# A PEER tile's weighted rows: from one VectorE instruction to ScalarE and GpSimd

### Which function is being tuned?

```python
def block(xb):                       # 128 tokens x 1024
    ...                              # top 16 of 128 + 128 keys in each of 8 heads -> eidx, g
    u = u_tab[eidx]                  # 128 tokens x 128 slots x 1024
    act = jax.nn.gelu(jnp.einsum("thkd,td->thk", u, xb))
    coef = g * act
    return jnp.einsum("thk,thkd->td", coef, v_tab[eidx])

x = x + mix(rmsnorm(x))              # gMLP and RG-LRU branches
x = x + peer(rmsnorm(x), ...)
```

### Which lines change?

The 32 odd slots below 64 of tile 0 no longer go by VectorE. ScalarE multiplies the v half of the ring row in place by the coefficient, right after it made the coefficient. GpSimd adds the result to `x`. In GpSimd's queue the add of a slot stands behind the third gather that follows the slot's place in the order, so between gathers; a ring row is free for the next gather when its add is done. The remaining slots, and all other tiles, stay as they were.

```diff
     t, k = divmod(s, SLOTS)
-    if t == 0:
-        return k < SLOTS // 2 and k % 2 == 1
-    return k >= SLOTS // 2 or (t == 2 and k % 5 in (1, 3))
+    return t > 0 and (k >= SLOTS // 2 or (t == 2 and k % 5 in (1, 3)))
+
+def by_pool(s):
+    return s < SLOTS // 2 and s % 2 == 1
+
+def by_pe(s):
+    return not by_vector(s) and not by_pool(s)
...
+def pool_order():
+    made, held = [], []
+    for item in ORDER:
+        if item[0] in ("dot", "udot"):
+            made.append(("whole" if item[0] == "dot" else "u", item[1]))
+            held = [(left - 1, add) for left, add in held]
+            while held and held[0][0] <= 0:
+                made.append(held.pop(0)[1])
+        if item[0] == "mix" and by_pool(item[1]):
+            held.append((3, ("add", item[1])))
+    return made + [add for _, add in held]
...
 def freed(eng, g):
...
             elif by_vector(s):
                 eng.wait_ge(vadds, ON_DVE[s])
+            elif by_pool(s):
+                eng.wait_ge(padds, ON_POOL[s])
             else:
                 eng.wait_ge(vdone, ON_PE[s])
...
+            def add_weighed(s):
+                x = xt[:, X_PLACE[SPARSE[s // SLOTS]]]
+                pool.wait_ge(weighed, ON_POOL[s])
+                if ON_POOL[s] > 1:
+                    pool.wait_ge(padds, ON_POOL[s] - 1)
+                nc.gpsimd.tensor_tensor(x, x, ring[:, PLACE["whole", s][0] // 2, D:2 * D], ALU.add).then_inc(padds, 1)
+
+            for item in POOL_ORDER:
+                if item[0] == "add":
+                    add_weighed(item[1])
+                else:
+                    gather(item)
...
             def gelu(s):
...
-                if not by_vector(s):
+                if by_pool(s):
+                    v_row = ring[:, PLACE["whole", s][0] // 2, D:2 * D]
+                    a.wait_ge(coefs, s + 1)
+                    A.activation(v_row, v_row, ACT.Copy, scale=coef[:, e:e + 1]).then_inc(weighed, 1)
+                if by_pe(s):
                     n = ON_PE[s]
...
             def take(t):
...
-                v.wait_ge(vadds, ON_DVE[SLOTS * (n + 1) - 1])
+                if n:
+                    v.wait_ge(vadds, ON_DVE[SLOTS * (n + 1) - 1])
+                else:
+                    v.wait_ge(padds, ON_POOL[SLOTS - 1])
```

More of the change, by code:

```diff
@@ L176, in by_vector @@
     t, k = divmod(s, SLOTS)
-    if t == 0:
-        return k < SLOTS // 2 and k % 2 == 1
-    return k >= SLOTS // 2 or (t == 2 and k % 5 in (1, 3))
+    return t > 0 and (k >= SLOTS // 2 or (t == 2 and k % 5 in (1, 3)))
[3 more added lines that the diff above has]
+    return not by_vector(s) and not by_pool(s)
 WHOLE = len(SPARSE) * SLOTS
-ON_PE = [sum(not by_vector(k) for k in range(s + 1)) for s in range(WHOLE)]
-ON_DVE = [s + 1 - ON_PE[s] for s in range(WHOLE)]
+ON_PE = [sum(by_pe(k) for k in range(s + 1)) for s in range(WHOLE)]
+ON_DVE = [sum(by_vector(k) for k in range(s + 1)) for s in range(WHOLE)]
+ON_POOL = [sum(by_pool(k) for k in range(s + 1)) for s in range(WHOLE)]
 GATHERS = [("whole" if item[0] == "dot" else "u", item[1]) for item in ORDER if item[0] in ("dot", "udot")]
+def pool_order():
[9 more added lines that the diff above has]
+    return made + [add for _, add in held]
+POOL_ORDER = pool_order()
 def ring_places():
@@ L432, in hybrid_layer @@
         vadds = sem("vadds")
+        weighed = sem("weighed")
+        padds = sem("padds")
         prep_step = sem("prep_step")
@@ L598, in _, with gather @@
                                         pattern=[[0, GROUPS], [1, P]], channel_multiplier=-1).then_inc(pool_set, 1)
-            for g in GATHERS:
+            def gather(g):
                 kind, s = g
@@ L1465, in weigh @@
             def weigh(s):
-                if by_vector(s):
+                if not by_pe(s):
                     return
@@ L1469, in weigh @@
                 first = k == 0
-                final = not any(not by_vector(o) for o in range(s + 1, s - k + SLOTS))
+                final = not any(by_pe(o) for o in range(s + 1, s - k + SLOTS))
                 if first and s:
```

### What does the profiler show before the change?

The page is one execution under the profiler, slowest core; times in us unless marked ns, Lnnn a source line. Parts: engine busy times, 40 slices in busy tenths (PEclk is TensorE's granted clock), DMA queues, the critical chain, the costliest instruction groups (busy, mean ns, idle before and its releaser), DMA issues.

```text
span 1842.6 us, 17478 instructions
## 1 busy us (share of the span) xinstructions
PE 1470.5 (80%) x4706; PEld 797.9 (43%) x4706; DVE 1464.2 (79%) x2979; ACT 635.5 (34%) x1935; POOL 783.0 (42%) x667
## 2 busy tenths in 40 slices
PE   6799796666666651976868999899998888999997
PEld 5485343433333210733745555333334555433332
DVE  1278788999998969769999989997667989766665
ACT  4335534222222221250037877221114667311111
POOL 2023233475776668748733334322222444422220
PEclk9899898887777785988979999999999888999999
DMA  9389999899999999999979989999998999999996
GB/s 353 144 325 409 373 353 375 317 376 381 399 379 394 365 409 371 392 344 366 406 277 331 344 313 350 418 417 417 417 417 335 362 351 370 400 417 417 417 417 250
DMA packets 146482, 675.78 MB, mean 367 GB/s; under 512 B 15216, under 2 KB 15472, under 8 KB 97232
## 3 DMA queue, kind: packets, MB, share of 16 engines
q0 software_dynamic: 92832, 538.39, 74.8%
q1 hardware_dynamic: 50496, 132.68, 18.7%
q10 hardware_dynamic: 3056, 3.61, 0.6%
HBM read 671.61 MB, written 3.01 MB: 366 GB/s over the span
## 4 chain that ended last, share of the span: by engine, by line
DMA 30%; PE 29%; DVE 21%; issue 10%; ACT 7%; POOL 2%; ACTq 0%; DVEq 0%; POOLq 0%; SPq 0%
DMA arena<-experts 20%; DMA ring<-experts,idc 10%; PE accY L1476 7%; PE pb L1461 7%; DVE ring L903 6%; PE pb L1281 4%; DVE ring L892 4%; PE pb L1290 2%; PE pb L1450 2%; ACT arena L1206 2%; PE pq L1407 2%; PE pb L1299 2%; DVE arena L952 2%; PE pb L1306 2%; POOL ring L616 1%
## 5 line engine op out<-in xcount | busy, mean ns | idle before, releaser
L614 POOL DMA_INDIRECT ring<-experts,idc x384 | 445.7, 1161 | 892.3 <-DVE xt L912 393.3
L1476 PE MATMUL accY<-ring,diag 128*128 128x512 f32 x792 | 458.9, 715 | 217.9 <-ACT diag L1192 217.6
L892 DVE CUSTOM_DVE_ANT_0 ring<-ring,h 128x1024 f32<-128x1024 f32 x384 | 466.6, 1222 | 194.3 <-DMA ring<-experts,idc 193.5
L1461 PE MATMUL pb<-arena 128*128 128x512 f32 x1024 | 473.0, 607 | 21.0 <-DMA arena<-experts 14.4
L616 POOL DMA_INDIRECT ring<-experts,idc x256 | 327.1, 1278 | 121.4 <-issue 76.0
L1181 ACT ACTIVATE ge<-zt 128x1 f32<-128x1 f32 x384 | 76.7, 200 | 790.9 <-DVE zt L892 789.3
L1476 PEld LDWEIGHTS accY<-ring,diag 128*128 128x128 f32 x792 | 160.3, 220 | 431.8 <-ACT diag L1192 294.5
L1461 PEld LDWEIGHTS pb<-arena 128*128 128x128 f32 x1024 | 186.3, 191 | 306.1 <-issue 196.4
L912 DVE SCALAR_TENSOR_TENSOR xt<-ring,coef,xt 128x1024 f32<-128x1024 f32 x186 | 238.4, 1282 | 6.5 <-ACT coef L1185 6.4
L1407 PE MATMUL pq<-arena 128*128 128x256 f32 (+1 forms) x768 | 153.2, 360 | 8.8 <-ACT arena L1176 4.7
L903 DVE CUSTOM_DVE_ANT_0 ring<-ring,arena 128x1024 f32<-128x1024 f32 x128 | 152.9, 1220 | 8.5 <-DMA ring<-experts,idc 7.9
(11 more groups left out here) (174 smaller groups left out, 1123.8 us busy)
## 6 DMA issues: line engine op xcount, KB each, us to landing
arena<-experts SPq DMA_DIRECT2D x128, 512.0 KB, 15.1
arena<-w_q SPq DMA_DIRECT2D x12, 2048.0 KB, 19.5
arena<-w_in SPq DMA_DIRECT2D x11, 2048.0 KB, 20.7
ring<-experts,idc POOLq DMA_INDIRECT x640, 9.2
arena<-w_out SPq DMA_DIRECT2D x4, 2048.0 KB, 21.0
ring<-w_out SPq DMA_DIRECT2D x2, 2048.0 KB, 21.6
xt<-x_all SPq DMA_DIRECT2D x5, 512.0 KB, 13.5
y_all<-xt ACTq DMA_DIRECT2D x5, 512.0 KB, 3.5
```

The costliest lines, as they stand in the source:

```text
L614: nc.gpsimd.indirect_dma_start(ring[:, at // 2], None, experts, index).then_inc(gat[at], 16)
L892: V.tensor_tensor_reduce(out=half(g), in0=half(g), in1=h2[:], scale=1.0, scalar=0.0, op0=ALU.mult, op1=ALU.add, accum_out=zt[:, s % 8:s % ...
L1461: ins = T.matmul(pb[:, 2 * j + k], cm[:, i, j * P:(j + 1) * P], vring[:, n % VRING, k * 512:(k + 1) * 512], start=i == 0, stop=i == BLOCKS ...
L1476: ins = T.matmul(accY[:, j], diag[:, (n - 1) % DIAGS], ring[:, place, D + j * 512:D + (j + 1) * 512], start=first, stop=final)
```

### How fast was the old version?

| | |
|---|---|
| time, median of 3 | 1841.43 us (1837.32 to 1843.55) |
| profiled execution, its own time | 1844.83 us |
| its span in the profile | 1842.6 us |
| busy TensorE / VectorE / ScalarE / GpSimd | 1470.5 / 1464.2 / 635.5 / 783.0 us |
| moved by DMA | 675.78 MB, mean 367 GB/s |
| chain that ended last | DMA 30%, TensorE 29%, VectorE 21%, issue 10%, ScalarE 7%, GpSimd 2% |

### What happened to the run time?

New time over old: 1.0078, so slower.

The changed kernel takes 1853.25 us (median of 20) against 1840.69 us before (median of 20): the ratio on record is 1.0078, 95% interval 1.006 to 1.0095. The two medians lie 12.6 us apart, and the ratio makes the cost some 14 us. The forecast was 1835 us.

A forecast was written before the change was run, and what follows sets the result against it. The prediction took the DMA limit as the bound: of 41.0 us off VectorE, 11.6 us usable, some 6 us kept after gather delays, 1841.4 - 6 = 1835 us, 8 times in 10 between 1822 and 1852.

The forecast's parts named there:

- The change frees VectorE for 41.0 us: Between 120 and 352 us, VectorE loses 32 weighted adds of 1282 ns, 41.0 us.
- the way to the other side: GpSimd's add well over 3 us or slowed VectorE products; late gathers add 16 us: 1857 us; slower had chance 0.23.
- At most 11.6 us can be won, since the DMA engines already stand at 0.95: Between 120 and 352 us, a DMA share of 0.95 over 232 us leaves 11.6 us to the DMA limit.
- Half of it is lost as gathers stand behind adds of 2 us in GpSimd's queue: GpSimd issues gathers in order, each second one behind a 2 us add; about half of 11.6 us lost, some 6 kept.
- ScalarE has room for 32 scalings of 1.2 us, and GpSimd's add takes 1.3 to 2.6 us: In the 232 us stretch, scalings need 38 of ScalarE's 131 us free; adds 41 to 83 of GpSimd's 159 us.

### Why was the prediction wrong?

**Main cause.** The change took 1853.25 us against 1840.69 us, ratio 1.0078, and not the 1835 us of the forecast, because GpSimd's adds and VectorE's operations with two inputs exclude each other from SBUF, the on-chip memory that both work in, on top of a delay of the gathers that had already used up the gain. With GpSimd's adds left out and all else as in the change, VectorE was busy 1426.9 us; with them, 1462.0 us. So 35 of the 37.3 us that VectorE had been relieved of came back to it as standing still inside its instructions. Given fills in place of the adds, which read nothing, at the same place and with the same waits, GpSimd left VectorE's products of u with `h2` at 1220 ns, as long as before, instead of 1520 ns. With fills of 1.81 us the ratio was 1.0034 (1.0007 to 1.006), and with fills of 2.34 us, as long as an add, 1.0011 (0.9987 to 1.0036), instead of 1.0078 (1.006 to 1.0095). The difference, 0.0044 to 0.0067 of 1842 us, is 8 to 12 us, most of the loss of 14 us. The granted TensorE clock can't make this difference: over the runs of the change and of either fill it was 0.895 to 0.896 in the mean.

In the trace of the changed kernel a product of VectorE takes 3.37 us and ends 1.08 us behind GpSimd's add; the add took 3.08 us as it had begun while VectorE was still in a two-operand instruction. All 16 products of the stage that take over 1.3 us end so, 1.07 to 1.10 us behind an add. The Trainium skill, "SBUF — State Buffer", section "SBUF: two separate sides", calls the port pair of VectorE and GpSimd "an **exclusive lock**, not a bandwidth split"; apart from VectorE's two-port modes it is taken by a VectorE instruction with two SBUF inputs, and that only against a GpSimd operation that reads SBUF. The traces agree: adds, which read, stretched the products to 1520 ns, and fills, which only write, left them at 1220 ns.

Step by step:

- *The change frees VectorE for 41.0 us.* This step failed: the 41.0 us of instructions made up 37.3 us of busy time, as neighbours overlap a little, and with the adds on GpSimd VectorE's busy time fell only from 1464.2 to 1462.0 us, a net relief of 2.2 us, since 35 us of it came back. The durations of GpSimd's and VectorE's instructions were summed as if each engine ran beside the other, and a collision of the two stood in the sum at nothing; it was only named as the way to the other side, with 1857 us as its time. It happened. That the time came within 4 us of that figure is in part luck: the 16 us there were 32 late gathers of half a microsecond with an add of well over 3 us, while the adds took 2.51 us in the mean, and the delay of the gathers and the standing of VectorE each made a part.
- *At most 11.6 us can be won, since the DMA engines already stand at 0.95.* Right in size: with the adds left out the kernel took 0.9953 of the time before, 8.7 us less, though VectorE was 37 us less busy. The transfers rose from 369 to 377 GB/s, and VectorE's wait for gathers in the stage grew to 36.2 us. The reason is not shown to be the DMA engines alone, whose share went from 0.95 to 0.96, as GpSimd's gathers waited 118.0 us in that stage for TensorE to free a ring row.
- *Half of it is lost as gathers stand behind adds of 2 us in GpSimd's queue.* Right in kind, too small in size, and the second step that failed: 6 us were allowed. From the kernel without adds to the two that fill, with the wait for ScalarE, the ratio goes from 0.9953 to 1.0011 and 1.0034, 11 to 15 us. This alone uses up the gain. An add of 32 columns, which leaves little but the wait, already costs 0.9989 - 0.9953, some 7 us; the intervals of these two steps are a quarter of a per cent to each side.
- *ScalarE has room for 32 scalings of 1.2 us, and GpSimd's add takes 1.3 to 2.6 us.* Right: a scaling took 1.148 us, an add 2.34 us at the shortest and 2.51 us in the mean, and the gain of 8.7 us was had with the scalings in place. The Trainium skill, "GPSIMD Engine Reference", section 3.1, gives 4497 ns for an add of 2048 columns, which halves to an estimate of 2.25 us; the trace has 2.34 us.

So the change is -8.7 us of gain, 11 to 15 us for the queue and 12 to 8 us for the collision, together +14 us; by the way the parts were taken they must add up, so the sum proves nothing. The split between the last two is rough: the fills differ by 4 us for no known reason, inside their intervals, and both parts act on the same gathers. Which of the two is larger is not shown. What is shown is that the loss does not need the adds' wait for ScalarE: full adds that need no such wait still cost (1.0065, 1.0035 to 1.0095), and so does the change with the adds one gather later, where that wait fell from 52.7 to 1.9 us and the ratio was 1.0102 (1.0062 to 1.0143), though at a granted clock of 0.86 in the stage and with other waits in its place. No run has GpSimd read without adding, so that it is the reading is shown only by adds against fills.

### What carries over to other kernels?

An elementwise operation moved from VectorE to GpSimd need not be a relief by its length: here, where VectorE's instructions read two operands from SBUF, 35 of 37.3 us came back as VectorE's standing time, so compare the mean duration of the unchanged VectorE groups before and after, not only the busy sum. An add put into the queue that issues gathers also held them back, by its wait and by its own time, for 11 to 15 us here. And where transfers stand at a share of 0.95, work the gain out from what is left of the transfers first; here it was 9 us for 37 us of relief.

### What did the runs show of the hardware?

- A VectorE instruction that waits for GpSimd's read counts as busy: VectorE's busy share was 79% before and after, with 35 us of standing hidden in it.
- Short operations are held too: VectorE's TENSOR_TENSOR on 32 columns took 1414 ns in the mean of four in the change, 192 ns before. One TENSOR_SCALAR on 32 columns, with one tensor operand, took 2.82 us and ended with GpSimd's add; the other three of the stage took 0.18 us, and why this one was held stays open. A FIND_INDEX8 during an add took its usual 0.28 us.
- A fill by GpSimd of 2048 columns (1812 ns) did not stretch the products (1220 to 1222 ns), though 26 to 31 of them overlapped fills.
- Without GpSimd's wait for ScalarE the products were held longer, not more often: 1520 ns in the mean and 16 of them over 1.3 us with the wait of 52.7 us, 1636 and 1643 ns and 17 of them in the two kernels where it was 5.1 and 1.9 us.
